# Reordering the first stage of a two-group streaming encoder layer: first feature block's work, late evacuations, weight splits and one load

**Profile.** How to read it: one execution, slowest core, us unless ns; L and a number is a source line. 1 busy time by engine, 2 the same in 40 slices (tenths; PEclk the granted TensorE clock), 3 DMA queues, 4 the chain that set the end, 5 groups by cost and what they waited for, 6 DMA issues and landing times.

```text
span 463.1 us, 7130 instructions; the slowest of 8 cores (456.4 to 463.1 us)
## 1 busy us (share of the span) xinstructions
PE 430.0 (93%) x2884; PEld 380.2 (82%) x2884; DVE 204.6 (44%) x307; ACT 141.6 (31%) x269; POOL 131.4 (28%) x230
## 2 busy tenths in 40 slices
PE   0579999979999999999999999997999999999994
PEld 0137777668989989979877888997999999999994
DVE  2625547766353453186338876564002145500001
ACT  2635455620000003253389665205000000011111
POOL 1200000039467481010411120002355566680001
PEclk9999999988999999999999999999999999999998
DMA  8999694324765448892400000029999999999301
GB/s 224 319 343 322 166 310 117 113 91 150 213 190 174 134 140 281 238 228 74 181 2 1 0 1 1 2 79 297 342 337 333 302 325 340 339 284 350 131 1 52
DMA packets 26991, 87.18 MB, mean 188 GB/s; under 512 B 3152, under 2 KB 4432, under 8 KB 26960
## 3 DMA queue, kind: packets, MB, share of 16 engines
q1 hardware_dynamic: 26960, 86.74, 59.6%
HBM read 85.35 MB, written 1.38 MB: 187 GB/s over the span
## 4 chain that ended last, share of the span: by engine, by line
PE 86%; DMA 5%; ACT 4%; DVE 2%; SPq 2%; issue 1%; DVEq 0%; ACTq 0%
PE psum L1954 19%; PE psum L1712 14%; PE psum L1579 14%; PE psum L1645 6%; PE psum L1587 5%; PE psum L1876 4%; PE psum L1907 4%; DMA ada_over_h<-in_ada 3%; PE psum L1649 3%; PE psum L1932 3%; PE psum L1622 2%; PE psum L1850 1%; PE psum L1692 1%; DMA raw_weights_a<-in_w 1%; PE psum L1803 1%; PE psum L1855 1%
## 5 line engine op out<-in xcount | busy, mean ns | idle before, releaser
L1712 PE MATMUL psum<-weights_a,h_hi 128*128 128x288 f32 (+1 forms) x256 | 68.5, 357 | 2.8 <-DVE weights_a L1239 2.8
L1954 PE MATMUL psum<-h,raw_weights_c 128*128 128x147 f32 (+1 forms) x512 | 65.9, 289 | 1.8 <-ACT h L1203 1.8
L1954 PEld LDWEIGHTS psum<-h,raw_weights_c 128*128 128x128 f32 x512 | 65.0, 189 | 2.5 <-issue 2.0
L1712 PEld LDWEIGHTS psum<-weights_a,h_hi 128*128 128x128 f32 x256 | 45.4, 193 | 8.5 <-DVE weights_a L1239 3.0
L1712 PE MATMUL psum<-weights_a,h_lo 128*128 128x288 f32 (+1 forms) x128 | 44.9, 351 | 0.0
L880 POOL TENSOR_TENSOR rope_cos_part<-rope_inputs,rope_slots 128x128 f32<-128x128 f32 (+1 forms) x32 | 13.4, 439 | 101.8 <-ACT rope_inputs L1102 81.3
L1256 DVE SCALAR_TENSOR_TENSOR ada_sums<-ada_raw,silu_c,ada_sums 128x512 f32<-128x512 f32 x42 | 33.3, 836 | 18.4 <-DMA ada_raw<-in_ada 18.4
L1645 PE MATMUL psum<-h_hi,weights_a 128*128 128x512 f32 x128 | 37.0, 411 | 0.4 <-ACT h_hi L1072 0.4
L1579 PE MATMUL psum<-u,raw_weights_c 128*128 128x147 f32 x268 | 34.1, 288 | 0.0
L1579 PEld LDWEIGHTS psum<-u,raw_weights_c 128*128 128x128 f32 x268 | 33.8, 189 | 0.0
L1645 PEld LDWEIGHTS psum<-h_hi,weights_a 128*128 128x128 f32 x128 | 23.3, 193 | 8.5 <-issue 2.5
(11 more groups left out here) (251 smaller groups left out, 795.7 us busy)
## 6 DMA issues: line engine op xcount, KB each, us to landing
raw_weights_c<-in_w SPq DMA_DIRECT2D x47, 512.0 KB, 15.5
raw_weights_a<-in_w SPq DMA_DIRECT2D x26, 512.0 KB, 9.7
ada_raw<-in_ada SPq DMA_DIRECT2D x26, 512.0 KB, 4.1
raw_weights_b<-in_w SPq DMA_DIRECT2D x17, 512.0 KB, 9.3
x_slots<-in_x SPq DMA_DIRECT2D x4, 1024.0 KB, 11.5
ada_over_h<-in_ada SPq DMA_DIRECT2D x8, 512.0 KB, 17.6
ada_late<-in_ada SPq DMA_DIRECT2D x8, 512.0 KB, 13.5
ada_over_weights<-in_ada SPq DMA_DIRECT2D x6, 512.0 KB, 18.4
```

The lines of the kernel that those rows point to most:

```text
L1712: ins = pe.matmul(dst, x[:, k, cols], weights(part, k), start=(k == 0 and j == 0), stop=(k == KT - 1 and j == 2))
L1954: ins = pe.matmul(out[:, Q * j + at:Q * j + Q], w[:, P * k:P * k + P], hn[:, k, at:], start=(k == 0), stop=(k == KT - 1))
```

**Old kernel.**

- time: 465.3 us and 515.77 us in two runs, median 490.53 us
- profiled execution: 465.13 us, span 463.1 us on the slowest core
- cores: 456.4 to 463.1 us, granted clock 0.988 to 0.993
- TensorE (PE) busy: 430.0 us, 93%
- VectorE (DVE), ScalarE (ACT), GpSimd (POOL) busy: 204.6, 141.6, 131.4 us
- DMA: 87.18 MB, mean 188 GB/s

**Reference program.**

```python
mod = (jax.nn.silu(c) @ p["w_ada"][l] + p["b_ada"][l])[:, None, :]
sh1, sc1, g1, sh2, sc2, g2 = jnp.split(mod, 6, axis=-1)
h = rmsnorm(x, p["g_norm1"][l]) * (1.0 + sc1) + sh1
...
z = h @ p["w_in"][l]
zq, zkv, zkr, rq, rk, rv, rg, sq, sk, sv = jnp.split(z, splits, axis=-1)
```

**Patch.** Block 0 of the first stage leaves the common loop. Its row, columns, first product and first high part now stand ahead of the second column tile's rstd on ScalarE; TensorE makes the columns of block 0 ahead of the last sum of squares, and the first tile's projections on either side of row 1. The products and low parts of the two column tiles become stages of their own. At the end of the stage, the evacuations of F10 to F12 and the latents' second sum stand ahead of the splits of chunks 7 and 8 instead of between them, and weight chunk 10 is loaded ahead of adaLN chunk 20.

```diff
 def plan_stages():
-    out = [("silu", 0), ("squares", 0), ("squares", 1), ("x_rstd", 0), ("split", 0), ("x_rstd", 1), ("ada_row", 0),
-           ("ada_column", 0)]
-    for k in range(KT):
-        out += [("h_first", k)]
+    out = [("silu", 0), ("squares", 0), ("squares", 1), ("x_rstd", 0), ("split", 0), ("ada_row", 0),
+           ("ada_column", 0), ("h_product", (0, 0)), ("h_first", 0), ("h_low", (0, 0)), ("x_rstd", 1),
+           ("h_product", (1, 0)), ("h_second", 0), ("ada_row", 1), ("h_low", (1, 0)), ("ada_column", 1), ("split", 1)]
+    for k in range(1, KT):
+        out += [("h_product", (0, k)), ("h_product", (1, k)), ("h_first", k)]
         if k + 1 < KT:
             out += [("ada_row", k + 1)]
-        out += [("h_second", k), ("h_low", k)]
+        out += [("h_second", k), ("h_low", (0, k)), ("h_low", (1, k))]
         if k + 1 < KT:
             out += [("ada_column", k + 1)]
-        if k in (0, 2, 4):
+        if k in (2, 4):
             out += [("split", k // 2 + 1)]
...
-    out += [("f_out", (0, 0)), ("f_out", (0, 1)), ("f_out", (0, 2)), ("f_out", (0, 3)), ("ln_add", 0), ("split", 7)]
-    out += [("f_out", (1, 0)), ("f_out", (1, 1)), ("f_out", (1, 2)), ("split", 8), ("ln_add", 1), ("ada", 18)]
+    out += [("f_out", (0, 0)), ("f_out", (0, 1)), ("f_out", (0, 2)), ("f_out", (0, 3)), ("ln_add", 0)]
+    out += [("f_out", (1, 0)), ("f_out", (1, 1)), ("f_out", (1, 2)), ("ln_add", 1), ("split", 7), ("split", 8), ("ada", 18)]
     out += [("split", 9), ("f_out", (1, 3)), ("lat_norm", 0), ("split", 10), ("t1_out", 0)]
...
             load_chunk(9)
-            load_ada(20)
             load_chunk(10)
-            for n in range(21, 24):
+            for n in range(20, 24):
                 load_ada(n)
...
                 x_sums(1, 0)
                 pe.wait_ge(s_prep, 1)
                 ada_rows(0)
+                ada_columns(0)
                 x_sums(1, 1)
-                ada_columns(0)
+                wait_chunk(0)
+                project(0, (0, 1), 0)
                 ada_rows(1)
-                for k in range(KT):
+                project(0, (2, 3), 0)
+                ada_columns(1)
+                project(1, (0, 1, 2), 0)
+                ada_rows(2)
+                for k in range(1, KT):
```

More of the change, by code:

```diff
@@ L1300, in _ @@
                     add_squares(i)
[L1301 to L1308, removed]
-                elif what == "h_low":
[L1310 to L1317, removed]
+                elif what == "h_product":
+                    c, k = i
+                    cols = slice(CW * c, CW * c + CW)
+                    if c == 0:
+                        wait_read(dve, f"AC{k}", "A")
+                    if k == 0:
+                        dve.wait_ge(s_rb, c + 1)
+                    dve.scalar_tensor_tensor(out=xT[:, k, cols], in0=xT[:, k, cols], scalar=scale1[:, k:k + 1],
+                                             in1=rb[:, cols], op0=ALU.mult, op1=ALU.mult).then_inc(s_hn, 1)
+                elif what == "h_low":
+                    c, k = i
+                    cols = slice(CW * c, CW * c + CW)
+                    dve.wait_ge(s_hn, 2 * k + c + 1)
+                    dve.wait_ge(s_hhi, 2 * k + c + 1)
+                    shift = (mod if c else shift_ctx)[:, k:k + 1]
+                    dve.scalar_tensor_tensor(out=h_lo[:, k, cols], in0=xT[:, k, cols], scalar=shift,
+                                             in1=h_hi[:, k, cols].bitcast(F32), op0=ALU.add, op1=ALU.subtract)\
+                        .then_inc(s_h, 1)
                 elif what == "f_out" and i[1] >= 2:
```

**Estimate beforehand.** TensorE, busy for 93% of the span, was taken to bound the kernel. Gains of 1.7 + 1.0 + 2.8 + 3.0 = 8.5 us, less some 0.5, gave 8 us off 465.3: 457.3 us, range 453 to 463.

**Outcome.** New time over old: 0.9934, so faster.

The changed kernel takes 461.72 us in the median of 11 runs (460.97 to 463.49), the kernel before 465.20 us in the same comparison; the ratio is 0.9934, 95% interval 0.9916 to 0.9952. In some executions of every kernel but the changed one, cores ran at a granted clock of 0.97 or less and took some 466 us or more; the experiments' times and mean spans leave these executions out, so that the kernel with the split of chunk 1 moved rests on four executions and the one without block 0's part on one, and the profile of that last kernel is of an execution in which cores 4 and 5 ran so from about 170 us on.

A forecast was written before the change was run, and what follows sets the result against it.

The forecast's parts named there:

- way to no gain: End of first stage: VectorE still delivers split 10 late, gap and slow clock stay, new stall eats start's gain: 464 us.
- The term for the start: Start of first stage: earlier row 0 copy lets first projection start near 28.8 us; net gain 1.5 to 2 us.
- a new stall of about 1 us: Ahead of block 1: only one tile's projections and row 2 in front, a weight split still between; about 1 us.
- The term for the latents' second sum: End of first stage: the latents' second sum waits 1.0 us for VectorE; 1.0 us entered in the sum.
- The term for T2's wait and its slow clock: End of first stage: chunk 10 loaded some 4 us earlier wins back 2.8 us of wait and 3.0 us of clock.
- the forecast's own deduction: In the sum of gains: some 0.5 us taken off for a remaining gap.
- everything behind should move forward whole: Behind the first stage's end: all is TensorE work and should move forward whole; no size of its own.

**Why the prediction was wrong.**

The forecast was 457.3 us, a gain of 8 us; the measured gain is 3.5 us (465.20 to 461.72 us, ratio 0.9934 with an interval of 0.9916 to 0.9952). The time lies in the forecast's range of 453 to 463 us, but of the terms of its sum only the one for the latents' second sum came out. Its way to no gain (chunk 10's split is late all the same, the gap and its slow clock stay) did not come true either. In what follows T1 and T2 are the two products per 128 tokens behind the projections, chunk 10 is the last weight chunk that T2 waits for, and row 0 and row 1 are TensorE's sums for the shift and scale of blocks 0 and 1.

**The main cause of the gain is the end of the first stage, not its start.** Two edits there work on the same place. Loading weight chunk 10 ahead of adaLN chunk 20, alone, gave 462.87 us, beside 465.10 us for the kernel before, and took the wait ahead of the first T2 away on all eight cores. Evacuating F10 to F12 and adding the latents' squares ahead of the splits of chunks 7 and 8, alone, gave 463.05 us, beside 464.87 us: it brought the first T1 forward by 1.2 us and cut the T2 wait from a mean of 1.9 to 0.6 us. With both, the mean core reaches the first column sums behind T2 3.7 us sooner after its row 0 than before (1.24 + 2.50, from 66.19 to 64.95 and from 27.23 to 24.73 us), and the two together without block 0's part show the same two stretches as the whole change.

**The term for the start, 1.5 to 2 us, was wrong: the waits show 0.2 us of it, and the time nothing.** The forecast said that row 0's earlier copy would let the first projection start near 28.8 us and that a new stall of about 1 us would leave 1.5 to 2 us. The projection did start there (28.75 us, 32.40 before), and the stall came, 1.29 us long. But 1.9 of those 3.6 us are only an exchange, as row 1 now stands behind the first projections and not ahead of them, and its 1.9 us are still to come. What is left is the 1.7 us from 30.53, where the steady work began before, to 28.8; from this the stall had still to be taken, which leaves 0.7 us by the forecast's figures and 0.4 by the measured stall, and the sum entered 1.7. The waits tell the same. On every core TensorE waited 1.71 us for row 0's copy and 0.84 us for the shift before the change, as on core 2 (total, times, longest):

```profile
PE psum L1630 <- ACT ada_rows L1057: 1.7, 1, 1.7
PE psum L1622 <- ACT shift_ctx L1068: 0.8, 1, 0.8
```

That is 2.55 us in all; it now waits 0.50 us, 0.55 us and, ahead of block 1, 1.28 us, together 2.34 us on the mean core. With block 0's part alone the kernel took 465.23 us, beside 465.10 us (ratio 1.0001, 0.9984 to 1.0018, so a gain of 0.7 us at the most). What makes the stall is the weight split of chunk 1: it keeps its place between columns 1 and block 1's product, while TensorE now has less to do in the meantime. With that split moved behind block 1 the stall vanished on all eight cores, the waits at the start fell to 1.05 us, the stretch from row 0 to T1 from 64.95 to 64.03 us and the mean span from 457.57 to 456.34 us (four executions).

**The term for the latents' second sum, 1.0 us, was right:** its wait of 1.02 us is gone on every core, and the stretch to the first T1 fell by 1.24 us.

**The term for T2's wait and its slow clock, 5.3 us after the forecast's own deduction, was mis-sized.** The mechanism held: chunk 10 left about 5 us earlier, and the wait and the low clock went together. But 2.8 us of wait and 3 us of clock were rows of the page's core, core 2, one of the two slowest of one execution. There the stretch from T1 to the column sums did fall by 5.6 us (30.37 to 24.73). The other cores waited 0.9 to 2.9 us: chunk 10 was 4.29 to 6.38 us on its way, and on each core the wait was this time less 3.43 us. And only two of eight, cores 2 and 6, fell to a granted clock of 0.50 behind the wait. On the mean core the stretch lost 2.5 us, so 2.5 is what could be won there. Core 2 as a whole ran 7.1 us shorter in the profile after (463.1 to 456.0 us), but the time is that of the slowest core, and that was now core 7. Which core is slowest changes from execution to execution: in 23 executions of the kernel before, each of the eight was it at least once.

**The step "everything behind should move forward whole" failed in part.** The adaLN sums that follow T2 did not move forward by as much as the matmuls: on the mean core the last of them ended 0.85 us ahead of the third column sums, which need it, before the change and 0.46 us ahead after. On core 7 of the changed kernel the third column sums waited 0.43 us for it and the matmuls behind ran at 0.50, shown by its windows:

```profile
169.00:171.00 2.00, 2.00 (x13) 2.00 (x13) 1.77 (x4) 0.00 (x0) 0.00 (x0) 0.72 1.03 414
171.00:173.00 2.00, 2.00 (x9) 2.00 (x9) 0.92 (x1) 0.00 (x0) 0.00 (x0) 0.50 1.08 296
173.00:175.00 2.00, 2.00 (x16) 2.00 (x16) 0.00 (x0) 0.00 (x0) 0.00 (x0) 0.93 0.93 261
```

This cost that core 2.4 us (37.56 us from the second column sums to the retention's own keys, 35.19 on five other cores) and made it the slowest. The same happened, by 2.0 to 2.7 us, on one core each of the kernels with the load alone moved, with the evacuations alone moved, with all of the change but the load, and with the split of chunk 1 moved as well; it happened on no core of the kernel before or of the one with block 0's part alone. Over the eight cores it is 0.33 us. Behind 180 us the mean core took 0.52 us longer than before; there the cores differ by 1.1 to 2.5 us within each kernel, and what sets that stays open.

So in the profiles the mean core gained 0.20 us by the arrival of its first data, which is chance as far as the profiles tell, 1.24 and 2.50 us by the change, and lost 0.33 and 0.52 us, which makes the 3.1 us between the mean spans of 460.34 and 457.23 us. The time follows the slowest core, and the change also brought the cores closer together: over 23 executions of the kernel before and 12 of the changed one, from two comparisons, the mean core's span fell by 2.3 us (459.86 to 457.57) and the slowest core's by 2.9 us (462.88 to 459.97).

**What to carry to other kernels.**

The page of the slowest core shows waits near their worst; before a wait goes into a sum, read it on every core. The mean is the safer figure unless the same core is slowest each time; here the slowest core's span fell somewhat more than the mean one's (2.9 us against 2.3), perhaps because the wait that was closed had differed from core to core. When work is moved ahead in one engine's list, what fills the time until the next dependent step must be counted anew, with everything that still stands in between on the engines that feed it. In a list of loads that one engine issues in order, as here, a load that waits for a buffer holds all loads behind it: put the one that the matmuls need next ahead of it.

**What the runs showed of the hardware.**

What an idle stretch of TensorE costs beyond itself varies from core to core. Behind 2.9 us of waiting core 1 of the kernel before kept a granted clock of 1.00; behind 2.8 us core 2 ran at 0.50, and its stretch from T1 to the column sums took 5.6 us longer than without a wait (30.37 against 24.73 us). In the kernel with the evacuations alone moved, core 2 waited 1.96 us, fell to 0.50 and lost 3.8 us there (28.53 against 24.73 us). The Trainium skill, "TensorE: Matmul & The Clock Gate", Part 1, says that the number of slow matmuls after a kernel's start differs from run to run, because the monitor that gates the clock runs freely; these cores differ in the same way behind a wait in mid-kernel.

A wait of 0.43 us ahead of the third column sums, 16 matmuls of one column each, was followed by the lower level on core 7 of the changed kernel as well. At the same place 0.20 us on core 4 of the kernel with the load alone moved was followed by 0.50, and 0.19 us on core 0 of the kernel with the evacuations alone moved by 1.00 throughout. So a short wait is not always a cheap one, and its length alone does not tell.

The time that one and the same load takes differs as well. In the four kernels that issue adaLN chunk 20 some 0.4 us ahead of it, chunk 10 took 4.27 to 6.41 us from its issue to its landing, and 4.29 to 6.38 us on the eight cores of one execution of the kernel before. In the four kernels that issue it ahead of adaLN chunk 20, it took 3.30 to 3.98 us. What makes it differ from core to core no run here shows.
